# The expert loop of a two-layer diffusion step: one loop per weight buffer, tanh SiLU, last down product behind the loop

## The diff under test

On TensorE the loop over the blocks of one buffer now begins with the inner transposes of the block before and that block's up product, and goes on with token transposes and the down product of the block before; the code word of the next expert is loaded ahead of that loop, the token transposes behind the last block are left out, and the last block's inner transposes and down product stand behind the loop in `finish`. Half blocks transpose two pieces like full ones. SiLU is computed as 0.5 a (1 + tanh(a/2)) by one activation and two VectorE instructions, on 128x256 for both kinds of block. ScalarE copies the hidden values ahead of the block's result, and a full block is stored with one DMA in place of two. Buffers in `shared` move.

```diff
-            def hidden_T_full(i):
+            def hidden_T(i):
                 pe.wait_ge(hid_ready, i + 1)
                 for k in range(2):
                     ins = pe.transpose(psB[:, k * P:(k + 1) * P], hid[:, k * P:(k + 1) * P], ident)
                 ins.then_inc(hidT_full, 1)
-
-            def hidden_T_half(i):
-                pe.wait_ge(hid_ready, i + 1)
-                pe.transpose(psB[:, 0:P], hid[:, 0:P], ident).then_inc(hidT_full, 1)
...
+            def end_of(after, q, loads, half_block):
+
+                pe.wait_ge(down_in[q], loads * 16)
+                with pe.If(half_block > 0):
+                    down_half_block(after, expert_buffer(q))
                 with pe.Else():
+                    down_full_block(after, expert_buffer(q))
                 stop_here(pe, "pe")
 
-            def rest(L, turn, q, code):
-
-                full_blocks, blocks, start = code // 16 % 4, code // 64 % 4, code // 256
+            def blocks_of(L, turn, q, code, end):
+
+                full_blocks, blocks, start, before = code // 16 % 4, code // 64 % 4, code // 256, code % 4
+                loads, w = L * (E // BUFS) + turn, expert_buffer(q)
+                pe.wait_ge(up_in[q], loads * 16 + 16)
+                stop_here(pe, "pe")
                 with pe.Fori(0, blocks) as j:
                     i = start + j
-                    tokens_T(L, i + 1)
+                    with pe.If(before + j > 0):
+                        hidden_T(i - 1)
+                        with pe.If(full_blocks - j > 0):
+                            up_full_block(i, w)
+                        with pe.Else():
+                            up_half_block(i, w)
+                        stop_here(pe, "pe")
+                    with pe.If(end - i > 1):
+                        tokens_T(i + 1)
+                        stop_here(pe, "pe")
                     with pe.If(j > 0):
-                        pe.wait_ge(down_in[q], (L * (E // BUFS) + turn) * 16 + 16)
-                        down_full_block(i, expert_buffer(q))
+                        pe.wait_ge(down_in[q], loads * 16 + 16)
+                        down_full_block(i, w)
                     with pe.Else():
-                        down_before(L, turn, q, code)
+                        with pe.If(before > 0):
+                            end_of(i, (q - 1) % BUFS, loads + (q > 0), before // 2)
                         stop_here(pe, "pe")
-                    with pe.If(full_blocks - j > 0):
-                        hidden_T_full(i)
-                    with pe.Else():
-                        hidden_T_half(i)
-                    with pe.If(blocks - j > 1):
-                        up_block(L, q, i + 1, full_blocks - j - 1)
-                    stop_here(pe, "pe")
+                    stop_here(pe, "pe")
+
+            def places(L, turn, q, code, end):
+
+                following = expert_code(turn, q + 1) if q + 1 < BUFS else None
+                blocks_of(L, turn, q, code, end)
+                if q + 1 < BUFS:
+                    with pe.If(following // 4 % 4 > 0):
+                        places(L, turn, q + 1, following, end)
+                        stop_here(pe, "pe")
+
+            def finish(L, active):
+
+                code = pe.value_load(tabu[0:1, bass.ds(active + T_CODE, 1)], min_val=0, max_val=MOST)
+                after, half_block = code // 256, code % 4 // 2
+                at, loads = (active + (BUFS - 1)) % BUFS, L * (E // BUFS) + (active + (BUFS - 1)) // BUFS
+                hidden_T(after - 1)
...
-                with pe.Fori(0, turns) as turn:
-                    code, following = expert_code(turn, 0), expert_code(turn, 1)
-                    rest(L, turn, 0, code)
-                    places(L, turn, 1, following)
+                with pe.Fori(0, (active + (BUFS - 1)) // BUFS) as turn:
+                    places(L, turn, 0, expert_code(turn, 0), end)
+                finish(L, active)
...
+                gate_tanh(first)
+                tokens_out(first + 1)
+                hidden_out(first)
+                gate_tanh(first + 1)
+                tokens_out(first + 2)
...
+                with act.Fori(0, near - 1) as k:
+                    i = first + k
+                    hidden_out(i + 1)
+                    block_out(i + 1, k)
+                    gate_tanh(i + 2)
+                    tokens_out(i + 3)
...
-                        dve.wait_ge(up_exp, i + 1)
-                        ts(gate, gate, 1.0, None, ALU.add).then_inc(silu_step, 1)
...
-                        dve.reciprocal(gate, gate).then_inc(silu_step, 1)
...
-                        tt(gate, gate, a, ALU.mult).then_inc(silu_step, 1)
...
-                        tt(to, gate, g, ALU.mult).then_inc(hid_ready, 1)
...
+                    dve.wait_ge(up_tanh, i + 1)
+                    stt(silu2, silu2, 1.0, psD_a, ALU.add, ALU.mult).then_inc(silu_step, 1)
+                    dve.wait_ge(silu_step, i + 1)
+                    dve.wait_ge(hidT_full, i)
+                    stt(hid2, silu2, 0.5, psD_g, ALU.mult, ALU.mult).then_inc(hid_ready, 1)
```

More of the change, by code:

```diff
@@ L44 @@
 BLOCKS = (2 * T - E) // P + E
+FEWEST = 2 * TILES
 EXPERT = 6144
@@ L60 @@
 W_IN0, MODS0, W_OUT0, NEXT0, ITEMS = 0, 12, 28, 32, 40
-T_FIRST, T_ACTIVE, T_COUNT, T_LAST, T_NONE, T_CODE, T_STOP, T_WHO = 0, 1, 2, 3, 4, 5, 21, 22
+T_FIRST, T_ACTIVE, T_COUNT, T_LAST, T_NEAR, T_CODE, T_STOP, T_WHO = 0, 1, 2, 3, 4, 5, 21, 22
 N_TAB = T_WHO + E
@@ L252, in hybrid_step_kernel @@
         lead_eq = spare[:, 384:384 + 2 * TILES * P].rearrange("p (c s) -> p c s", c=2 * TILES)
-        xg = [spare[:, 1152:2176], shared[:, 3840:4864]]
+        xg = [spare[:, 1152:2176], shared[:, 3072:4096]]
         xT = shared[:, 1024:2048]
[L255 to L258, removed]
+        hid = shared[:, 2048:2304]
+        hidT = shared[:, 2304:2560]
+        silu = shared[:, 2560:2816]
+        yo = [shared[:, 4096 + D * b:4096 + D * b + D] for b in range(3)]
         fetched = [shared[:, 1024 * i:1024 * i + 1024] for i in range(6)]
@@ L298, in hybrid_step_kernel @@
         gcol_ready = sem("gcol_ready")
-        xT_full, xT_ready, up_full, up_exp, hid_ready, hidT_full, hidT_ready, down_full, yo_ready = (
-            sem(n) for n in ("xT_full", "xT_ready", "up_full", "up_exp", "hid_ready", "hidT_full", "hidT_ready",
+        xT_full, xT_ready, up_full, up_tanh, hid_ready, hidT_full, hidT_ready, down_full, yo_ready = (
+            sem(n) for n in ("xT_full", "xT_ready", "up_full", "up_tanh", "hid_ready", "hidT_full", "hidT_ready",
                              "down_full", "yo_ready"))
@@ L640, in router, with tokens_T @@
                 produced(ins, ("logit", t))
-            def tokens_T(L, i):
-                pe.wait_ge(xT_ready, i + L)
+            def tokens_T(i):
+                pe.wait_ge(xT_ready, i)
                 def transposed(b):
@@ L665, in lead_rows, with up_full_block @@
                 return ins
-            def up_full_block(L, i, w):
-                pe.wait_ge(xT_ready, i + L + 1)
+            def up_full_block(i, w):
+                pe.wait_ge(xT_ready, i + 1)
                 pe.wait_ge(hid_ready, i)
@@ L673, in up_full_block, with up_half_block @@
                 ins.then_inc(up_full, 1)
-            def up_half_block(L, i, w):
-                pe.wait_ge(xT_ready, i + L + 1)
+            def up_half_block(i, w):
+                pe.wait_ge(xT_ready, i + 1)
                 pe.wait_ge(hid_ready, i)
@@ L721, in expert_code @@
                 return pe.value_load(tabu[0:1, bass.ds(turn * BUFS + (T_CODE + q), 1)], min_val=0, max_val=MOST)
[L723 to L728, removed]
-                    with pe.Else():
-                        down_full_block(after, expert_buffer(q))
-                    stop_here(pe, "pe")
@@ L744, in up_block @@
                 with pe.Else():
-                    up_half_block(L, i, expert_buffer(q))
+                    down_full_block(after, expert_buffer(q))
                 stop_here(pe, "pe")
-            def rest(L, turn, q, code):
-                full_blocks, blocks, start = code // 16 % 4, code // 64 % 4, code // 256
+            def blocks_of(L, turn, q, code, end):
[3 more added lines that the diff above has]
+                stop_here(pe, "pe")
@@ new lines, in places @@
+            def places(L, turn, q, code, end):
[10 more added lines that the diff above has]
+                hidden_T(after - 1)
+                with pe.If(at > 1):
+                    with pe.If(at > 2):
+                        end_of(after, 3, loads, half_block)
+                    with pe.Else():
+                        end_of(after, 2, loads, half_block)
@@ L776, in places @@
                     stop_here(pe, "pe")
                 with pe.Else():
-                    down_before(L, turn, q, code)
+                    with pe.If(at > 0):
+                        end_of(after, 1, loads, half_block)
+                    with pe.Else():
+                        end_of(after, 0, loads, half_block)
```

(172 more changed lines are left out.)

## The program it belongs to

```python
gates = jnp.sum(jax.nn.one_hot(top_e, N_EXPERTS, dtype=jnp.float32) * top_w[..., None], axis=-2)
a = jnp.einsum('bld,edf->blef', h, w1)          # d = 1024, f = 256
g = jnp.einsum('bld,edf->blef', h, w3)
hid = jax.nn.silu(a) * g * gates[..., None]     # two experts per token have a gate that isn't 0
return jnp.einsum('blef,efd->bld', hid, w2)
```

## Where the time went without the edit

| what | value |
|---|---|
| time, median of 3 | 990.37 us |
| profiled execution, its own time | 990.04 us |
| its span | 988.1 us |
| TensorE matmuls busy | 794.0 us, 80% of the span |
| ScalarE, VectorE, GpSimd busy | 22%, 37%, 11% |
| granted TensorE clock, mean | 0.912 |
| reciprocal in the loop (L1598) | 28 times, 34.7 us, mean 1239 ns |
| exponential, hidden copy, token copy | on ScalarE, 0.28 to 1.02 us each |

### Its profile

How to read it: one execution, slowest core, us unless ns; L and a number is a source line. 1 busy time by engine, 2 the same in 40 slices (tenths; PEclk the granted TensorE clock), 3 DMA queues, 4 the chain that set the end, 5 groups by cost and what they waited for, 6 DMA issues and landing times.

```text
span 988.1 us, 14111 instructions
## 1 busy us (share of the span) xinstructions
PE 794.0 (80%) x4092; PEld 519.3 (53%) x4093; DVE 363.6 (37%) x840; ACT 213.8 (22%) x513; POOL 107.9 (11%) x157
## 2 busy tenths in 40 slices
PE   3899998889985798888319999987898577999810
PEld 2685555556875554535118655645587564445400
DVE  1203223553676412222183130265527561122227
ACT  0320102543000122222124101154500111223210
POOL 0310100000110101112143000000001011001020
PEclk9999999999995999999659999989999578999965
DMA  9972594694064899897283423239220379964241
GB/s 377 381 281 88 216 405 156 265 357 190 20 235 193 320 422 398 308 429 227 75 347 146 171 85 129 109 117 380 109 86 23 127 285 420 424 257 147 65 149 64
DMA packets 39510, 221.89 MB, mean 225 GB/s; under 512 B 4976, under 2 KB 5808, under 8 KB 22544
## 3 DMA queue, kind: packets, MB, share of 16 engines
q1 hardware_dynamic: 19008, 155.50, 39.9%
q0 software_dynamic: 11952, 49.17, 13.5%
q10 hardware_dynamic: 8480, 16.33, 4.6%
HBM read 193.65 MB, written 27.33 MB: 224 GB/s over the span
## 4 chain that ended last, share of the span: by engine, by line
PE 66%; DVE 11%; issue 7%; DMA 6%; PEld 3%; ACT 2%; POOL 1%; ACTq 1%; PEldq 0%; SPq 0%; DVEq 0%; POOLq 0%
PE psum L535 19%; PE psum L671 7%; PE psum L532 7%; PE psum L680 6%; PE psum L496 4%; PE psum L616 4%; PE psum L701 3%; PEld psum L616 3%; PE psum L480 3%; DMA big<-in_weights 3%; PE psum L712 3%; PE psum L649 2%; PE psum L638 2%; DMA big<-in_experts 2%; PE psum L662 1%
## 5 line engine op out<-in xcount | busy, mean ns | idle before, releaser
L535 PE MATMUL psum<-big 128*128 128x384 f32 x576 | 186.8, 486 | 0.0
L535 PEld LDWEIGHTS psum<-big 128*128 128x128 f32 x576 | 109.1, 190 | 74.8
L680 PE MATMUL psum<-big,shared 128*64 128x256 f32 x576 | 72.5, 408 | 18.9 <-issue 14.8
L616 PE MATMUL psum<-big 128*128 128x256 f32 x384 | 83.4, 379 | 1.7 <-ACT big L1013 1.7
L1596 DVE TENSOR_SCALAR shared<-shared 128x128 f32<-128x128 f32 (+1 forms) x28 | 7.0, 251 | 206.9 <-ACT shared L1084 206.9
L616 PEld LDWEIGHTS psum<-big 128*128 128x128 f32 x384 | 72.8, 190 | 12.0 <-issue 2.1
L671 PE MATMUL psum<-big,shared 128*128 128x512 f32 x160 | 71.0, 597 | 9.2 <-issue 7.7
L532 PE MATMUL psum<-big 128*128 128x256 f32 x288 | 66.9, 395 | 6.7 <-DMA big<-in_weights 3.7
L480 PE MATMUL psum<-const,big 128*128 128x128 f32 x160 | 31.3, 308 | 49.1 <-ACT big L898 28.3
L680 PEld LDWEIGHTS psum<-big,shared 128*64 128x64 f32 x576 | 47.9, 147 | 40.2 <-issue 24.4
L532 PEld LDWEIGHTS psum<-big 128*128 128x128 f32 x288 | 56.8, 199 | 15.5 <-ACT big L905 7.3
(11 more groups left out here) (242 smaller groups left out, 929.7 us busy)
## 6 DMA issues: line engine op xcount, KB each, us to landing
big<-in_weights SPq DMA_DIRECT2D x80, 1024.0 KB, 7.3
big<-in_experts SPq DMA_DIRECT2D x22, 2048.0 KB, 16.1
big<-in_experts SPq DMA_DIRECT2D x22, 1024.0 KB, 12.4
moe_rows<-ln_b POOLq DMA_DIRECT2D x3, 3584.0 KB, 26.9
moe_rows<-shared ACTq DMA_DIRECT2D x20, 256.0 KB, 5.1
moe_rows<-shared ACTq DMA_DIRECT2D x36, 128.0 KB, 7.6
ln_b<-in_ln POOLq DMA_DIRECT2D x4, 1024.0 KB, 6.4
gate_b<-mod_rows POOLq DMA_DIRECT2D x4, 1024.0 KB, 7.4
```

The lines of the kernel that those rows point to most:

```text
L535: ins = pe.matmul(bank(name)[:, 0:T], w[piece][:, k, part * P:(part + 1) * P], hT[:, k, :], start=(k == 0), stop=(k == KC - 1))
L616: ins = pe.matmul(y[:, 256 * n:256 * n + 256], mix[:, k, t * P:(t + 1) * P], w[:, k, :], start=(k == 0), stop=(k == KC - 1), skip_group_ch ...
L680: ins = pe.matmul(psD[HALF * j:HALF * j + HALF, 0:DE], xT[:, k * P:k * P + HALF], w[:, 2 * DE * k + DE * j:2 * DE * k + DE * j + DE], star ...
```

## A guess before measuring

TensorE was taken to set the pace in the expert loop, with idle time between its pieces to win. 14 + 8 + 2 - 3 = 21 us, less 2 for weights, leaves 19: 971 us, range 958 to 984.

## Measured

Run time went down by 2.2%.

The kernel after takes 968.11 us (median of 4 runs, 967.52 to 969.54) against 990.67 us of the kernel before beside it (4 runs): ratio 0.9777, 95% interval 0.9758 to 0.9796. The profiled execution has a span of 966.4 us, 21.7 us less than before.

The account below looks back on a forecast made before the run.

Parts of the forecast that it names:

- The control behind the down product, 14 us: Expert loop on TensorE: of 22.5 us issue idle ahead of up products, 14 come back once control stands behind down product.
- The tanh SiLU, 2 us: VectorE's SiLU: dropping the reciprocal wins 2 us, as VectorE held TensorE up only 2.6 us before full blocks' transposes.
- The tail, 8 us: End of each layer: 2.21 us gap and 1.75 us needless token transposes go; 4 us per layer, 8 in all.
- ScalarE's order: Layer's tail: last hidden copy no longer waits behind a block copy; counted within the tail's 4 us per layer.
- The wider half blocks, 3 us: Inner transposes: 18 half blocks now transpose twice, at about 0.2 us each, 3 us lost.
- The weights, 2 us: Expert loop: DMA engines about 90% busy in several slices, so a faster loop may wait for weights; 2 us allowed.

## Looking back

### Why the time was right and most of its terms were not

The prediction said 971 us and the kernel took 968.11 us. Its sum was 14 us for control moved behind the down product, 8 for the tail, 2 for the tanh SiLU, less 3 for wider half blocks and 2 for waits on weights. The main cause as measured: the gain of 22.6 us has two separate parts. The two tails behind the last up products fell from 26.9 to 13.1 us, for the most part by the new end of the loop. The two loop stretches fell by 9.9 us, and the tanh SiLU is enough for that: put alone into the kernel before, it took 12.6 us out of the same stretches and brought the whole kernel to 973.11 us against 989.26. The rewriting with the exponential SiLU kept brought it to 974.56 us. So either one alone gives about two thirds of the gain.

**The control behind the down product, 14 us: the idle was read rightly, its cure was not.** TensorE's stream comes to the inner transposes, has to wait until VectorE has the hidden values ready, and only then goes on to the branches and register loads that stand ahead of the next up product. How much of this control, whose parts were not timed one by one, shows as idle time depends on how long before the down product's end the hidden values are ready. One boundary between two experts in layer 0 (start us, us, engine, line), in the kernel before:

```profile
370.40 1.94 PE L712 MATMUL psum<-big,shared 128*64 128x512 f32 x8
...
371.85 0.29 DVE L1603 TENSOR_TENSOR shared<-shared,psum 128x128 f32<-128x128 f32 x1
372.26 0.14 PEld L693 LDWEIGHTS psum<-const,shared 128*128 128x128 f32 x1 [0.81 <-DVE shared L1603]
...
374.18 7.11 PE L671 MATMUL psum<-big,shared 128*128 128x512 f32 x16 [1.59 <-issue]
```

and the same boundary with only the tanh SiLU changed:

```profile
367.30 1.94 PE L712 MATMUL psum<-big,shared 128*64 128x512 f32 x8
...
367.50 0.29 DVE L1599 SCALAR_TENSOR_TENSOR shared<-shared,psum 128x128 f32<-128x128 f32 x1
...
369.17 0.33 PE L693 MATMUL psum<-const,shared 128*128 128x128 f32 x1
...
369.85 0.67 PE L671 MATMUL psum<-big,shared 128*128 128x512 f32 x1 [0.36 <-issue]
```

VectorE ends at 372.14 before, 0.2 us ahead of the down product's end (372.34), and the up product starts 2.04 us after it. With tanh it ends at 367.79, 1.45 us ahead of the down product's end (369.24), and the up product starts 2.06 us after it. The control takes the same two microseconds; the earlier hidden values let 1.4 of them run under the down product instead of 0.2, and the idle time falls from 1.59 to 0.36 us. It is the same at the other boundaries: wherever TensorE idled ahead of the next expert's up product in layer 0's loop stretch, that product started 1.96 to 2.29 us behind the hidden values before (seven places) and 2.01 to 2.24 us with tanh (four). The page "Perfetto Trace Analysis" of the Trainium skill, section "Sequencer Loop", says that the sequencer itself executes control instructions and only queues engine instructions; the trace agrees, since the control runs while queued matmuls go on.

The rewritten loop shortens the same idle by the other way. With the exponential SiLU put back into it, one up product behind a full down product starts 1.03 us after the hidden values (399.28 to 400.31), where the loop before took 2.29 us for the same block (396.34 to 398.63), and its two loop stretches were 5.2 us shorter than before. So each remedy works, but on the same microseconds: of TensorE's 18.6 us of idle time in the loop stretches the loop alone left 10.0, tanh alone 7.3 and both 6.6. The 14 us were thus too many, 8.6 by the rewriting alone and 0.7 on top of tanh. In length of the stretches it is 5.2 us by the loop, 12.6 us by tanh and 9.9 us by both. That both together are 2.7 us behind tanh alone lies in TensorE's busy time (195.1 against 191.7 us), of which the wider half blocks explain up to 2.5 us; single profiles of the same loop differ by 2 us. And the rewritten loop keeps a gap where four buffers are done and its outer loop turns: 1.51, 1.34 and 1.36 us of issue in layer 0, in front of the inner transposes. With the inner transposes put back to the end of the pass the kernel took 980.32 us, so in this loop their place matters; the control between them and the next expert's up product is longer there, 4.3 to 4.5 us from the hidden values to the up product when the outer loop turns and 2.2 to 2.9 us elsewhere, against 2.0 to 2.3 in the old loop.

**The tanh SiLU, 2 us: this step failed.** It took 2.6 us of TensorE's waits that the profile gives to VectorE (with those ahead of the half blocks' transposes 3.7) as all that a faster VectorE can win. The lateness of VectorE also decided how much of the "issue" behind its wait was exposed, and that was the larger part: with tanh alone the issue ahead of the up products fell from 22.5 to 11.9 us,

```profile
PE psum L680 <- issue: 10.1, 8, 2.5
...
PE psum L671 <- issue: 1.8, 4, 0.6
```

and the loop stretches by 12.6 us.

**The tail, 8 us: right in kind, too small.** It was 13.8 us, and the traces split it in four. The gap behind the last up product (2.21 and 2.07 us in the two layers) is gone, 4.3 us. So are the transposes for the block that does not exist (1.75 and 1.15 us), 2.9 us. The last down product waits 2.45 and 2.38 us for ScalarE in place of 2.75 and 2.95, 0.9 us. The rest, 5.8 us, is the clock, which the prediction left out: over the tails the granted clock was 0.74 and 0.75, that is 2.4 GHz for half of them and 1.2 GHz for the other half, and after it is 1.00. The two tails' matmul time fell from 16.85 to 8.19 us, far more than the transposes left out. ScalarE's order, which the prediction credited, is worth 0.8 us in the tails and nothing in the time (968.15 us with the old order).

Both the new end and the tanh SiLU bear on this clock. With tanh and without those transposes, but with the old end, the gap stayed (2.82 us in layer 0), the down products behind it took 3.60 us instead of 1.94, and the tails took 25.8 us. With the new end and the exponential SiLU the tails took 16.7 us: the gap stayed away, but the inner transposes waited 0.65 us for VectorE, and the last down products took 3.44 and 2.88 us. So most of the tails' gain needs the new end, and 3.6 us of it the tanh SiLU as well. What in the old end makes the gap was not isolated; the profile puts it to issue, and it came back in none of the four kernels run with variants of the new end.

**The wider half blocks, 3 us: right.** The inner transposes' busy time went from 4.0 + 5.7 to 12.2 us, 2.5 us more.

**The weights, 2 us: not seen as a wait.** TensorE's waits that the profile gives to expert weights were 3.3 us before, both in layer 0's start,

```profile
PE psum L680 <- DMA big<-in_experts: 1.8, 1, 1.8
...
PE psum L671 <- DMA big<-in_experts: 1.5, 1, 1.5
```

and 2.7 us after, one wait at the end of layer 1's start. Yet the starts of the loops gained only 0.2 us of 57.2. The DMA engines are busy for 97% to 100% of these stretches before and after, which would fit a limit by the weights. But the entry of the rewritten loop also adds control of its own: in layer 0 2.90 and 1.28 us of issue ahead of the first token transposes and the first inner transposes, in layer 1 2.06 and 2.34 us. How the missing gain of the starts divides between the two was not isolated.

So the total came out close by luck, because the errors met: the tanh SiLU was 2 where it can carry the loop, the control was 14 where it adds little to that, and the tail was 8 where it was 13.8.

### What to carry to other kernels

Where an engine's stream waits for another engine and then goes through branches and register loads, the time that the profile calls issue can belong in part to that wait, as here: compare when the awaited result is ready with when the queued work ends, and price a faster producer by that, not by the named wait alone. Two changes that fill the same gap do not add up (8.6 and 11.3 us of idle time alone, 12.0 together), so try each alone. Look at the end of a loop by itself: a gap of two microseconds there can also cost the clock of what follows.

### What the runs showed that was not expected

The length of a gap does not tell by itself whether TensorE's clock falls behind it. The eight matmuls of a half block's down product take 1.94 us at the full clock. The last of them in a layer took 3.61 us behind a gap of 2.70 us (inner transposes put back to the end of the pass, layer 0) and 1.94 us behind a longer gap of 2.91 us (ScalarE's order put back, layer 1):

```profile
477.01 3.61 PE L709 MATMUL psum<-big,shared 128*64 128x512 f32 x8 [2.70 <-ACT shared L1097]
```

```profile
920.61 1.94 PE L709 MATMUL psum<-big,shared 128*64 128x512 f32 x8 [2.91 <-ACT shared L1090]
```

In the first TensorE had also idled for 2.58 us ahead of the up product before, in the second for 0.35 us; no run shows whether that decides it.

From the last down product of layer 1 to the end of the execution the kernel after takes 1.3 us longer than the kernel before, a tenth of the tails' gain. About 0.5 us of it is a wait of VectorE for one GpSimd instruction that took 1.66 us in this profile and 0.57 us in the one before; the rest stays open.
